# Putting each operation's last semaphore wait into the operation's own instruction

## What was changed

The last wait of every operation is attached to the operation's instruction; the other waits, where it has more than one, stay instructions of their own ahead of it. Waits at barriers and at the end of the program, which belong to no operation, stay as they are. The order of operations on every engine and the semaphore values are the same.

```diff
                     for waits, fn, inc in lst:
-                        for s_, v in waits:
+                        own = waits[-1:] if fn is not None else []
+                        for s_, v in waits[:len(waits) - len(own)]:
                             eng.wait_ge(s_, v)
                         if fn is not None:
                             ins = fn(eng)
+                            for s_, v in own:
+                                ins._wait_ge(s_, v)
                             if inc is not None:
                                 ins.then_inc(*inc)
```

## What the kernel has to compute

```python
u = rms_norm(x, norm_pre)
z = u @ w_in                                     # 1024 -> 8208
lru_x, lru_gate, gdn_qkv, gdn_gate, gdn_b, gdn_a, m_lru, m_gdn = split(z)
# RG-LRU branch: depthwise conv of width 4, two block-diagonal gates, a linear scan in time
lru_xc = conv(lru_x) + lru_conv_b
h = scan(a(lru_xc), b(lru_xc)); lru_out = h * silu(lru_gate)
# gated DeltaNet branch, 8 heads of 128, in chunks: conv, silu, l2 norm of q and k
M = strict(kb @ k.T * decay);  P = -M;  Tinv = I
for _ in range(log2(chunk)):  Tinv = Tinv + Tinv @ P;  P = P @ P
u_, w_ = Tinv @ (v * beta), Tinv @ (kb * exp(gc))
for each chunk:  v_new = u_ - w_ @ S;  o = q_dec @ S + a_qk @ v_new
                 S = S * exp(g_last) + k_dec.T @ v_new
gdn_out = rms_norm(o) * gdn_norm_w * silu(gdn_gate)
merged = sigmoid(m_lru) * (lru_out @ w_br_lru) + sigmoid(m_gdn) * (gdn_out @ w_br_gdn)
y = x + rms_norm(merged @ w_out, norm_post)      # outputs: y and the new states
```

## Where the time went without the edit

| what | before |
|---|---|
| time, median of 3 runs | 2010.33 us (2009.85 to 2062.44) |
| profiled execution: span of its slowest core | 2009.6 us (8 cores: 1990.9 to 2009.6) |
| instructions | 33137 |
| busy TensorE / VectorE / ScalarE / GpSimd | 1325.9 / 1249.6 / 1048.4 / 779.1 us |
| operations TensorE / VectorE / ScalarE / GpSimd | 8494 / 2447 / 2201 / 957 |
| mean granted TensorE clock, this core | 0.791 |

### Profiler output for the unedited kernel

How to read it: one execution, slowest core, us unless ns; L and a number is a source line. 1 busy time by engine, 2 the same in 40 slices (tenths; PEclk the granted TensorE clock), 3 DMA queues, 4 the chain that set the end, 5 groups by cost and what they waited for, 6 DMA issues and landing times.

```text
span 2009.6 us, 33137 instructions; the slowest of 8 cores (1990.9 to 2009.6 us)
## 1 busy us (share of the span) xinstructions
PE 1325.9 (66%) x8494; PEld 745.4 (37%) x8494; DVE 1249.6 (62%) x2447; ACT 1048.4 (52%) x2201; POOL 779.1 (39%) x957
## 2 busy tenths in 40 slices
PE   1447657676675586675576676555664557999986
PEld 0325335344343254353244344232221223444432
DVE  1646785867666757756766856847879882221255
ACT  2236656567555557555566465565676761111135
POOL 1024314434324343244245145136778783222225
PEclk9767777778777767677787677878887878999978
DMA  4330000301010201010200100002010003122067
GB/s 103 95 64 1 23 21 12 74 4 43 1 43 1 43 3 44 1 43 1 32 12 9 37 1 12 12 4 42 11 18 15 6 6 54 32 43 43 1 182 245
DMA packets 42805, 72.17 MB, mean 36 GB/s; under 512 B 3479, under 2 KB 21015, under 8 KB 42395
## 3 DMA queue, kind: packets, MB, share of 16 engines
q1 hardware_dynamic: 30526, 46.42, 7.9%
q0 software_dynamic: 12096, 23.63, 7.4%
HBM read 74.94 MB, written 18.73 MB: 47 GB/s over the span
## 4 chain that ended last, share of the span: by engine, by line
PE 37%; DVE 21%; issue 21%; ACT 10%; DMA 5%; POOL 4%; DVEq 1%; POOLq 0%; ACTq 0%; SPq 0%
PE ps L367 35%; DVE s_gcv L398 7%; DVE s_lxc L398 2%; DVE s_gpy L384 2%; ACT L379 2%; PE ps L371 2%; DVE s_lh L728 1%; ACT s_gpt L403 1%; POOL s_lbb L384 1%; DMA yp<-s_xn 1%; ACT s_gcv L379 1%; DMA s_wout<-wout 1%; DMA s_xt<-xp 1%; ACT s_gth L379 1%; DVE s_gvn L398 1%
## 5 line engine op out<-in xcount | busy, mean ns | idle before, releaser
L367 PE MATMUL ps<-s_xn,s_gw 128*128 128x512 bf16 (+1 forms) x1280 | 325.2, 416 | 55.9 <-ACT s_grt L379 10.8
L398 DVE SCALAR_TENSOR_TENSOR s_gcv<-ps,s_vecs,s_gcv 128x509 f32<-128x509 f32 (+4 forms) x360 | 226.7, 656 | 57.3 <-ACT s_gcv L379 42.7
L367 PEld LDWEIGHTS ps<-s_xn,s_gw 128*128 128x128 bf16 x1280 | 131.2, 113 | 223.8 <-issue 151.5
L367 PE MATMUL ps<-s_gpy,s_gpt 128*128 128x128 bf16 x1568 | 164.9, 236 | 56.2 <-DVE s_gpy L384 18.3
L384 POOL TENSOR_TENSOR s_gsq<-s_gcv 128x512 bf16<-128x512 f32 (+1 forms) x80 | 80.4, 1018 | 282.0 <-DVE s_gcv L398 246.8
L384 DVE TENSOR_TENSOR s_gpy<-ps,s_gpy 128x512 bf16<-128x512 f32 (+1 forms) x208 | 135.8, 659 | 82.0 <-PE ps L367 79.2
L398 DVE SCALAR_TENSOR_TENSOR s_mt<-s_ms,ps 128x512 f32<-128x512 f32 (+1 forms) x80 | 48.6, 608 | 195.9 <-PE ps L367 194.6
L406 POOL CAST s_s<-s_s 128x128 bf16<-128x128 f32 x128 | 37.7, 296 | 338.3 <-DVE s_s L398 155.2
L379 ACT ACT_TABLE_LOAD x109 | 139.8, 1283 | 43.5 <-PE ps L367 20.6
L367 PE MATMUL ps<-s_gsq,s_onesb 128*128 128x512 bf16 (+1 forms) x80 | 38.4, 499 | 170.0 <-DVE s_gdn_out L398 111.4
L367 PEld LDWEIGHTS ps<-s_gpy,s_gpt 128*128 128x128 bf16 x1568 | 112.4, 106 | 83.8 <-issue 81.2
(11 more groups left out here) (209 smaller groups left out, 3214.6 us busy)
## 6 DMA issues: line engine op xcount, KB each, us to landing
s_xt<-xp SPq DMA_DIRECT2D x16, 512.0 KB, 7.1
s_gw<-winr POOLq DMA_DIRECT2D x32, 256.0 KB, 5.0
o_sgs<-s_snew SPq DMA_DIRECT2D x32, 256.0 KB, 2.5
s_xn<-xp SPq DMA_DIRECT2D x16, 512.0 KB, 6.4
yp<-s_xn SPq DMA_DIRECT2D x16, 512.0 KB, 4.1
s_mw<-winr POOLq DMA_DIRECT2D x16, 256.0 KB, 4.4
s_lwx<-winr POOLq DMA_DIRECT2D x8, 256.0 KB, 3.7
s_lwg<-winr POOLq DMA_DIRECT2D x8, 256.0 KB, 3.7
```

What stands on the lines that cost most here:

```text
L367: self.S.op("pe", lambda e, o=out, l=lhsT, r=rhs, a=start, b=stop: e.matmul(o, lhsT=l, rhs=r, start=a, stop=b), reads=reads, writes=writes ...
L398: e.scalar_tensor_tensor(out=o, in0=a, scalar=s, in1=b, op0=p, op1=q), reads=reads, writes=writes,
```

## A guess before measuring

The prediction took a chain of short operations handing over between engines, with no engine full, to set the end in the DeltaNet and RG-LRU phases; 55 us for hand-overs plus 10 for table loads gave 2010 - 65 = 1945 us, range 1885 to 1995.

## Measured

The kernel now needs 3.5% less time.

The kernel with the change takes 0.9649 of the time before (95% interval 0.9633 to 0.9665): 2010.3 us become about 1940 us, 70.6 us less. The median of all its six executions, 1966.41 us, is higher because three were disturbed on one die; the three others took 1938.5 to 1939.9 us, and all ratios here are of undisturbed executions.

The account below looks back on a forecast made before the run.

Parts of the forecast that it names:

- The hand-overs, 55 us: DeltaNet and RG-LRU phases, 120 to 1760 us: 0.04 us saved per hand-over, taken as 3.3% of 1640 us, 55 us.
- "Issue" as the size of the hand-overs: On the chain that sets the end: hand-overs between engines are the "issue" share, 21% of the span, about 420 us.
- The start and the end: First 120 us and output phase: the prediction's sum has no term for either, so no gain.
- The table loads, 10 us: ScalarE's 109 table loads: freed of the wait ahead, they run during it; 10 of 43.5 us waiting lie on the chain.
- The merge, nothing: Merge phase: TensorE is busy for 157 of 160 us, so the change gains nothing there.
- The way in which it could have been no faster: Gaps are semaphore travel and engine start-up, or TensorE's granted clock falls: about 2010 us; within 2% had chance 0.26.

## Looking back

### Why the prediction was right

**The cause.** A separate wait instruction that stands between a semaphore's rise and the operation that needs it costs about 69 ns on VectorE, 59 on ScalarE, 89 on TensorE and 78 on GpSimd, each time; 1104 such hand-overs lie on the chain that sets the end, which gives 82 us as a sum, and the change took 70.6 us off 2010 us. Two runs show that it is the place of the wait and not the number of instructions. With 6311 separate waits put back ahead of the operations, but on semaphores that had risen long before, the kernel took about 1946 us, 6.4 us more than without them. With the kernel before made to issue each last wait twice, 6631 instructions more that stand behind the rise, it took about 2115 us, 104.5 us more. The median time from rise to VectorE operation was 24 ns with no separate wait in between, 93 with one and 162 with two.

**The hand-overs, 55 us: right as a sum, both factors off.** The prediction took 0.04 us for a hand-over; the trace after shows 0.059 to 0.089 us. It guessed 50 hand-overs in the dense 40 us from 700 us on; the chain has 32 there. Its 55 us at 0.04 us each stand for some 1375 hand-overs from 120 to 1760 us, where the chain of the kernel before has 941. For these phases, 55 us stand against 49.4 us measured between the first DeltaNet weights and the merge's matmul train: a price too low and a count too high cancelled, which is luck. The count with the measured prices is no exact tool either: the 941 give 69 us there, 20 us more than was gained, and why is not shown. The lesson is that about three quarters of the gap between two dependent VectorE operations (0.08 to 0.11 us, of which 0.02 to 0.03 us are left) was the wait instruction, where the prediction took a third to a half of it.

**"Issue" as the size of the hand-overs: a wrong reading.** The prediction took the chain's 21% of "issue", about 420 us, for its hand-overs. At the medians from rise to start before the change (93 ns on VectorE, 135 on TensorE, 82 on ScalarE, 133 on GpSimd) the 1104 hand-overs come to about 118 us. The share entered no term of its sum.

**The start and the end, left out.** The prediction gave nothing to the first 120 us and the output phase. They gave 17 us (12.6 us on one and the same core) and 4.8 us: norm, transposes and the scalars of the gates are short dependent operations as well, 126 hand-overs in the first 100 us of the chain, or some 9 us at the prices above; the rest of these gains is not explained. That the whole sum, 65 us, comes so close to 70.6 us is in part luck too: its terms for the hand-overs and the table loads, 65 us, stand against 49.4 us in the phases between, and the two ends, put at nothing, gave 21.8 us.

**The table loads, 10 us: too much.** The loads did move ahead of their waits: ScalarE's wait before them fell from 43.5 to 6.1 us, and 22.2 us of it came back as wait between the load and its operation. But with those operations alone given a separate wait again, the wait before the loads rose to 34.9 us and the kernel lost only 3.4 us, within the overlap of the intervals. So idle time of ScalarE there is mostly off the chain.

**The merge, nothing: right.** Its train of 1248 matmuls took 236.18 us before and after. No wait on the chain interrupts it.

**The way in which it could have been no faster.** It was that the gaps are the semaphore's way and the engine's start, and that TensorE's granted clock falls as its work is packed closer. What is left of a gap on VectorE is 24 ns, so that part was small; the granted clock of the slowest core was 0.791 before and 0.798 after, and in the 880 us from 120 us on 0.75 and 0.76. Neither happened. The higher clock is not the gain either: TensorE was busy for 1325.9 us before and 1331.0 us after.

**By engine.** With TensorE's operations alone carrying their wait the kernel was 22 us faster, with VectorE's alone 40 us, with ScalarE's alone 15 us, where the hand-overs on the chain gave 29, 33 and 12. That TensorE's share is below the count and VectorE's above it is not explained by these runs: waits that have risen already also take their time when an engine has nothing else to do, which the count leaves out, but that was not tried by itself. GpSimd and the DMA queues were not tried alone either.

**What a wait leaves in the trace.** A VectorE wait is recorded with 21 ns, though a second one behind the rise costs 69 ns. In the Trainium skill, "Perfetto Trace Analysis", section "Sequencer-only Instruction (DRAIN, etc)", the profiler is said to report only such an instruction's execution, with the waiting and what follows it unseen. This case agrees: some 48 of the 69 ns stand in no record of the wait. With the wait inside the operation, 24 ns are left from the rise to the start. In the Trainium skill, "Vector Engine (DVE) Microarchitecture Reference", section "Instruction fetch and dispatch (NX sequencer)", an instruction's own semaphore wait is put ahead of the reading of its opcode. The prediction took an operation with its wait inside for already read when the semaphore rises. No run here shows where in the engine it waits; that 24 ns are left shows only that little can be left to do then.

### What to carry to other kernels

Where the chain is made of short operations that hand over, count its hand-overs and multiply by what one separate wait costs on the engine that receives (here 0.06 to 0.09 us; the pace at which separate waits in a row start, given below, shows it already in a trace of the kernel before, and the gap between two dependent operations bounds it from above). The sum is a rough estimate: here it gave 82 us for a gain of 71, and 84 us where a second wait behind each rise cost 104.5. Attach the wait that rises last to the operation itself, and leave the waits that rise early as they are, since these are passed under the operation ahead (6311 of them cost 6.4 us here). The change here attaches the last in the list, which in the trace after rose last in 685 of 890 VectorE operations with several waits and in 657 of 755 on ScalarE; whether choosing better for the others gains anything was not tried. Where an engine runs one unbroken train, expect nothing. The chain's share of idle "issue" is no sum to save from: it stood at 25% in a kernel that was 3.2% faster than one with 21%.

### What the runs showed of the hardware

Separate waits that follow one another directly start at a steady pace once their semaphores have risen: 68 ns apart on VectorE, 55 on ScalarE, 61 on GpSimd, 105 on TensorE, in the kernel before and in the one that issues each last wait twice alike. That is about the price per hand-over that the second wait had there (69, 56, 51 and 105 ns), although the wait itself is recorded with 21 ns on VectorE, 17 on ScalarE and GpSimd and 51 on TensorE.

A separate wait can start before the operation ahead of it in the program does, but not before that operation's own semaphore has risen. After the change 863 separate waits on VectorE stand directly behind an operation that carries its own wait: 179 of them start before that operation starts, none before its semaphore has risen, and the earliest 36 ns after the rise. In the kernel with a long-satisfied wait put ahead of every operation it is none of 2197, the earliest 32 ns after. So an operation with its own unsatisfied wait holds up the waits behind it, long-satisfied ones too, just as a separate wait does.

An activation-table load does not share in the wait of the operation that it serves: with the wait in the operation, the load of 1.28 us runs ahead of it (the wait before the 109 loads fell from 43.5 to 6.1 us, and that between the loads and their operations rose from 1.2 to 22.2 us).
